# A hybrid block on eight cores: small pieces of VectorE's and ScalarE's work change places, and TensorE multiplies ones in its pauses

## The chip, the cores and the metric

The kernel runs on the 8 cores of one Trainium2 chip, in one launch. Every core does the same program on its own 256 tokens; no core waits for another, so the time is that of the slowest core. The metric is device time in microseconds (us); the time before is 864.88 us, the median of three runs. A core has five engines with an instruction stream each: TensorE (PE, the matrix products), VectorE (DVE), ScalarE (ACT), GpSimd (POOL) and SyncE (SP, here for the transfers). They meet through semaphores only.

## The reference

```python
def reference(x, mem, ...):
    h = rmsnorm(x, norm_mix_pre)
    y = hybrid_mixer(h, ...)                        # one projection, three branches, w_out
    x = x + rmsnorm(y, norm_mix_post)
    y = memory_cross_attention(rmsnorm(x, norm_xa_pre), rmsnorm(mem, norm_mem), w_q, w_kv, w_o)
    x = x + rmsnorm(y, norm_xa_post)
    y = conv_gated_ffn(rmsnorm(x, norm_ffn_pre), w_up, conv_w, conv_b, w_down)
    return x + rmsnorm(y, norm_ffn_post)

def stick_breaking_attention(q, k, v):              # 8 heads of 64, blocks of 128 queries
    log_stay = where(s < t, log_sigmoid(-z), 0)     # z = q k / sqrt(64)
    tail = reverse_cumsum(log_stay) - log_stay
    w = where(s < t, exp(log_sigmoid(z) + tail), 0) # a scan along the keys
    return w @ v

def rg_lru(x, ...):                                 # after a causal convolution of 4 taps
    a = exp(-8 * r * softplus(-lam)); u = sqrt(1 - a * a) * (i * x)
    return scan(h = a * h + u)                      # a scan along the tokens
```

The sequence has 2048 tokens of width 1024, the memory 256 rows. All is fp32.

## The kernel before, in words

Each fp32 product is made of three reduced-precision products (`products`, L171 to L173): a matrix is split into a rounded part "hi" (a cast on ACT) and the rest "lo" (a subtraction on DVE or POOL), and hi×hi, hi×lo and lo×hi are added up in PSUM. So for each operand there is an ACT instruction, then one on DVE or POOL, and then PE may start. A weight matrix is used in units of 128 columns by 1024 rows; `W.hi` casts a unit (L143), `W.lo` makes its rest (L150, on POOL L158), `W.unit` is PE's wait for it.

The program has three stages, in each of which every engine's order is written out by hand.

**Stage one**, `own_projections`, projects the core's own tokens. PE starts with two units whose activations arrive in eight steps k (`h_lo`, made by DVE at L594), and ends with parts of the first keys and values for the attention. The stage ends with a branch on PE (L91 in the trace's waits).

**The attention**, `attention`, goes over the sequence in chunks of 256 tokens, from the core's own chunk backwards in the loop index `it` (0 to 7), for each a slot `s`=0 (the halo rows) and slots 1 to 8 (a head each); three more slots follow. In a slot DVE runs the stick scan (L1253) on what ACT prepared (`sb_leave`, L1146), POOL copies its end (L1050) and takes differences (`sb_take`, L1054), PE turns these (L1398), ACT casts them, DVE makes their rest (L1275), PE applies them to the values (L1411, L1415), and DVE adds the result up (L1285). In the same slots the next chunk's projections run: PE's `part`, ACT's casts (`sb_vs` at L1168), DVE's rests (L1267). The recurrence (`rg_lru`) of earlier chunks is spread over the slots by tables of slots (CONVOLVED, DECAYED, ROOTED, SWEPT): convolution taps L1301, the sweep (scan L1309, two of it, and copy L1312). In the last iteration, it=7, the projections are those of the memory's keys: DVE makes the memory's eight normalized rests (L1240), and a last tile of values is finished there as well.

**After the attention**, `after_attention`, come the memory's values, w_out, the norm behind it, the queries, the cross attention, w_o, the norm behind it, and the feed-forward part of 44 up units and the down product. Behind either norm stands a ramp: PE has nothing to multiply until DVE has normalized the first 128 columns, and then takes the first three units together, k by k, as `J.h_lo` comes (L1517; function `first_three`). `J.average` sums squares by a product with a matrix of ones (L1501, L1557). In the feed-forward part ACT casts the up units between its other work, five ahead of the unit in hand (`F.hi(act, min(u + 5, DOWN + 3))`), and POOL makes the rests of some.

Of the kernel before, what the change touches and what calls it, by code (L numbers as in the profile page):

```python
# [21 lines left out]
P = 128  # L22
# [331 lines left out]
def own_projections(nc, PS, C, A, B, yg_d, sg_d, sg_out):  # L354


    with Place(nc, "own") as S:
# [59 lines left out]
        with nc.Block() as block:  # L417
# [290 lines left out]
            def _(pe):  # L708
# [54 lines left out]

                first = W.unit(pe, P)
# [44 lines left out]
                part(7)  # L809

# [16 lines left out]
def attention(nc, PS, C, A, B, M, decay_d, input_d):  # L827
# [9 lines left out]
    with Place(nc, "sb") as S:  # L837
# [144 lines left out]
        with nc.Block() as block:  # L982
# [90 lines left out]
            def _(act):  # L1073
                nc.scalar.activation(ident_r[:, :], C["ident"][:, :], ACT.Copy)
# [41 lines left out]
                for g in range(len(slots)):  # L1116
# [40 lines left out]
                    if p:  # L1157
                        what, chunk, tile = p
                        bank = passing_bank(p)
                        if what == "m":  # L1160
                            act.wait_ge(W.used, tile + 1)
                            nc.scalar.activation(kth[:, tile], bank[:, 0:MEM], ACT.Copy).then_inc(kv_hi, 1)
                        else:
                            act.wait_ge(projected, his[p])
                        if what == "v":
                            if chunk >= 2:
                                act.wait_ge(applied, upto((chunk - 2) * SLOTS + SLOTS - 1))
                            nc.scalar.activation(vs[chunk % 2][:, tile, :, 0], bank.rearrange("p (h d) -> p h d", d=HD), ACT.Copy)\  # L1168
                                .then_inc(part_hi, 1)
                        elif what == "x":  # L1170
                            if chunk >= 2:
                                act.wait_ge(tapped, (CONV - 1) * (LT * (chunk - 2) + tile + 1))
                            nc.scalar.activation(xr[:, chunk % 2, tile, CONV - 1:CONV - 1 + CH], bank[:, 0:CH], ACT.Copy)\
                                .then_inc(part_hi, 1)
                        elif what == "k":
# [1157 lines left out]
```

## Time and profile before

| What | Value |
| --- | --- |
| Runs of the kernel | 839.62, 875.28, 864.88 us (median 864.88) |
| Profiled execution | 841.6 us, span 840.1 us on core 1, the slowest |
| Spans of the eight cores | 835.3 to 840.1 us |
| Mean granted clock of TensorE | 0.975 (cores 0 and 1) to 0.982 (cores 2 and 5) |
| PE busy | 772.5 us, 92% of the span |
| DVE, ACT, POOL busy | 572.2 us (68%), 488.2 us (58%), 337.5 us (40%) |

The busy shares say which engine has the most work. Where the remaining 8% of PE go is told by the waits, which name for each pause of PE the instruction that ended it. The granted clock is a second thing to look at: 1.00 is 2.4 GHz, 0.50 is 1.2 GHz, and a window with a value in between holds both. In a timeline the start of one matrix product to the start of the next is what a product costs; the duration beside it also holds its way through the array.

### The profile page before, as it was taken

The numbers are of one execution on the slowest core, as the hardware profiler recorded it, in microseconds if no ns is written. First come the engines' busy times: TensorE is split into PE (matmuls) and PEld (weight loads), VectorE is DVE, ScalarE is ACT, GpSimd is POOL, SyncE is SP. The second block draws the span as 40 slices with busy tenths as digits, with TensorE's granted clock in tenths as the row PEclk, the third lists the DMA queues.
The fourth block names the chain that finished last, engine by engine and source line by source line (L and its number), as shares of the span: only waits on it lengthen the run. The fifth ranks groups of instructions, "written<-read, shape, count | busy, mean of one in ns | idle before, by whom it ended". The sixth has DMA issues, their size and how long they took to land. (4 is left out here: it accounts for less than half of the span.)

```text
span 840.1 us, 17940 instructions; the slowest of 8 cores (835.3 to 840.1 us)
## 1 busy us (share of the span) xinstructions
PE 772.5 (92%) x5678; PEld 724.6 (86%) x5678; DVE 572.2 (68%) x952; ACT 488.2 (58%) x903; POOL 337.5 (40%) x393
## 2 busy tenths in 40 slices
PE   4999899999999999999978998899979999999993
PEld 4997798889989798888867888788879999999993
DVE  5648467787887878888778767676666665566332
ACT  5684254766757584756767745464446666666330
POOL 0068352635436272635523200010206788886002
PEclk9999799999999999999989999999999999999997
DMA  8754201002010101001222365422374455676401
GB/s 250 233 142 110 77 1 51 2 1 77 1 51 2 51 1 52 2 12 41 76 76 76 127 181 172 125 86 92 93 242 135 158 178 182 193 225 219 139 1 50
DMA packets 33290, 83.67 MB, mean 100 GB/s; under 512 B 3488, under 2 KB 16928, under 8 KB 33200
## 3 DMA queue, kind: packets, MB, share of 16 engines
q1 hardware_dynamic: 32112, 81.47, 31.8%
q0 software_dynamic: 1088, 1.06, 0.7%
q8 instruction: 49, 0.80, 0.4%
q14 instruction: 41, 0.34, 0.1%
HBM read 79.36 MB, written 2.11 MB: 97 GB/s over the span
## 5 line engine op out<-in xcount | busy, mean ns | idle before, releaser
L171 PE MATMUL PS<-blk_h_hi,all_res_whi 128*128 128x258 f32 x480 | 140.2, 292 | 12.7 <-DVE blk_h_lo L1517 9.2
L173 PE MATMUL PS<-blk_h_hi,all_res_wlo 128*128 128x258 f32 x480 | 137.4, 286 | 0.0
L172 PE MATMUL PS<-blk_h_lo,all_res_whi 128*128 128x258 f32 x480 | 137.3, 286 | 0.0
L1253 DVE TENSOR_TENSOR_SCAN sb_stick<-sb_leave,sb_start 128x514 f32<-128x514 f32 (+1 forms) x71 | 93.1, 1312 | 23.7 <-ACT sb_leave L1146 19.3
L171 PEld LDWEIGHTS PS<-blk_h_hi,all_res_whi 128*128 128x128 f32 x480 | 92.7, 193 | 15.9 <-issue 15.7
L1050 POOL COPY sb_left<-sb_stick 128x2 f32<-128x2 f32 (+1 forms) x71 | 13.1, 184 | 201.8 <-DVE sb_stick L1253 201.8
L172 PEld LDWEIGHTS PS<-blk_h_lo,all_res_whi 128*128 128x128 f32 x480 | 93.2, 194 | 0.2
L173 PEld LDWEIGHTS PS<-blk_h_hi,all_res_wlo 128*128 128x128 f32 x480 | 92.9, 194 | 0.0
L143 ACT ACTIVATE all_res_whi<-all_res_raw 128x1024 fp32r<-128x1024 f32 (+1 forms) x64 | 69.4, 1085 | 28.3 <-PE PS L173 27.6
L171 PE MATMUL PS<-all_h_h,all_res_kw_hi 128*128 128x256 f32 x256 | 74.8, 292 | 2.0 <-ACT sb_u L1096 1.2
L172 PE MATMUL PS<-all_h_h,all_res_kw_hi 128*128 128x256 f32 x256 | 72.4, 283 | 0.0
L173 PE MATMUL PS<-all_h_h,all_res_kw_lo 128*128 128x256 f32 x256 | 72.4, 283 | 0.0
L1054 POOL TENSOR_TENSOR sb_take<-sb_stick 128x512 f32<-128x512 f32 (+1 forms) x71 | 70.8, 997 | 0.4 <-POOL sb_left L1050 0.4
L158 POOL TENSOR_TENSOR all_res_wlo<-all_res_raw_ffn,all_res_whi 128x1024 fp32r<-128x1024 f32 (+1 forms) x24 | 59.3, 2471 | 13.8 <-ACT all_res_whi L143 13.0
L143 ACT ACTIVATE all_res_whi<-all_res_raw_ffn 128x1024 fp32r<-128x1024 f32 (+1 forms) x36 | 41.4, 1149 | 34.4 <-PE PS L173 34.4
L150 DVE TENSOR_TENSOR all_res_wlo<-all_res_raw,all_res_whi 128x1024 fp32r<-128x1024 f32 x40 | 49.4, 1235 | 16.9 <-ACT all_res_whi L143 16.7
L171 PE MATMUL PS<-all_res_vw_hi,all_h_h 128*128 128x512 f32 x128 | 51.5, 402 | 4.0 <-PEq L91 2.8
L171 PEld LDWEIGHTS PS<-all_h_h,all_res_kw_hi 128*128 128x128 f32 x256 | 49.1, 192 | 2.8 <-issue 2.5
L172 PE MATMUL PS<-all_res_vw_lo,all_h_h 128*128 128x512 f32 x128 | 51.0, 399 | 0.0
L173 PE MATMUL PS<-all_res_vw_hi,all_h_h 128*128 128x512 f32 x128 | 50.9, 398 | 0.0
L171 PE MATMUL PS<-tail_big_ah,all_res_whi 128*128 128x256 f32 x176 | 50.8, 289 | 0.0
L173 PE MATMUL PS<-tail_big_ah,all_res_wlo 128*128 128x256 f32 x176 | 49.6, 282 | 0.0
(335 smaller groups left out, 2540.1 us busy)
## 6 DMA issues: line engine op xcount, KB each, us to landing
all_res_raw_ffn<-w_up SPq DMA_DIRECT2D x26, 512.0 KB, 3.6
all_res_raw<-w_up SPq DMA_DIRECT2D x18, 512.0 KB, 3.7
all_res_raw<-w_kv SPq DMA_DIRECT2D x16, 512.0 KB, 3.5
all_x_x<-xT SPq DMA_DIRECT2D x7, 1024.0 KB, 7.3
all_res_raw_ffn<-w_down SPq DMA_DIRECT2D x10, 704.0 KB, 4.9
all_res_raw<-w_down SPq DMA_DIRECT2D x6, 704.0 KB, 5.4
all_res_raw<-w_out SPq DMA_DIRECT2D x8, 512.0 KB, 4.2
all_res_raw<-w_q SPq DMA_DIRECT2D x8, 512.0 KB, 3.5
```

The source lines that it names most:

```text
L143: self.nc.scalar.activation(hi, self.raw[u % self.RAW][:, 0:n], ACT.Copy).then_inc(self.hi_ready, 1)
L150: (ops or self.nc.vector).tensor_tensor(lo, self.raw[u % self.RAW][:, 0:n], f32(hi), ALU.subtract).then_inc(self.ready, 1)
L158: ops.tensor_tensor(lo, self.raw[u % self.RAW][:, 0:n], f32(hi), ALU.subtract).then_inc(self.ready, 1)
L171: nc.tensor.matmul(out, wh, xh, start=start, stop=False)
L172: nc.tensor.matmul(out, wh, xl, start=False, stop=False)
L173: return nc.tensor.matmul(out, wl, xh, start=False, stop=stop)
L1050: nc.gpsimd.tensor_copy(left[0:n, slots[g][1], 0:q].unsqueeze(2), stick[0:n, g % 2, 0:q, 0:1])\
L1054: nc.gpsimd.tensor_tensor(take[0:n, g % 2, 0:q], stick[0:n, g % 2, 0:q, 1:], stick[0:n, g % 2, 0:q, 0:CH], ALU.subtract).then_inc(weighed, 1)
L1253: nc.vector.tensor_tensor_scan(flat(stick[:, g % 2]), flat(leave[:, g % 2]), flat(start), 1.0, ALU.mult, ALU.add)\
```

## The change

Seven edits. (1) A new helper, `idle_products`, issues 128x128 products of ones with ones into a bank that nobody reads then. PE issues 24 of them ahead of its first unit (10 when the ones are there, 14 when the first quarter of the tokens has landed), 5 behind the last part of stage one, and in both ramps 9 ahead and 2 after each of the first four k. (2) The sweep of chunks 1 to 4 moves on DVE from the end of slot 1 to right behind slot 1's stick scan. (3) `clear`, which zeroes four small tiles, moves on DVE from ahead of the stick scan of slot (0, 2) to the end of slot (0, 4). (4) In slot (7, 0), ACT casts the last value tile between the fourth and fifth of the memory's eight casts and no longer behind the gates and the stick's own work; (5) DVE makes that tile's rest, and the rest of the first memory unit, ahead of the memory's eight rests instead of behind them and the halo's scan. (6) ACT casts the up unit of index 8, the ninth, after the third `base` and no longer after the fifth; (7) and the tenth after the fifth instead of the sixth.

```diff
+def idle_products(nc, C, bank, n):
+    for _ in range(n):
+        nc.tensor.matmul(bank[:, 0:P], C["ones"][:, :], C["ones"][:, :], start=True, stop=True)
...
+                pe.wait_ge(made, 2)
+                idle_products(nc, C, PS[:, 7], 10)
+                pe.wait_ge(x_in[0], 16)
+                idle_products(nc, C, PS[:, 7], 14)
                 first = W.unit(pe, P)
...
                 part(6)
                 part(7)
+                idle_products(nc, C, PS[:, 2], 5)
...
+                            if c == NC and k == KD // 2 - 1:
+                                cast_part(part(g))
...
-                    if p:
-                        what, chunk, tile = p
...
+                    if p and (it, s) != (NC - 1, 0):
+                        cast_part(p)
...
+                    if (it, s) == (NC - 1, 0):
+                        W.lo(dve, 1)
+                        rest_part(part(g))
...
-                        if c == NC:
-                            W.lo(dve, 1)
-                    if (it, s) == (0, 2):
-                        clear()
                     if has_unit(g):
...
+                    if s == 1 and chunk_at(SWEPT, g):
+                        sweep(chunk_at(SWEPT, g))
...
-                    c = chunk_at(SWEPT, g)
-                    if c:
...
+                    if (it, s) == (0, 4):
+                        clear()
+                    if s != 1 and chunk_at(SWEPT, g):
+                        sweep(chunk_at(SWEPT, g))
...
+                AHEAD = {2: 9, 4: 10}
...
-                    F.hi(act, min(u + 5, DOWN + 3))
+                    F.hi(act, min(max(u + 5, AHEAD.get(u, 0)), DOWN + 3))
...
                 def first_three(J, W, bank, freed, again):
+                    idle_products(nc, C, again, 9)
...
                         tile(0, k)
                         tile(1, k)
+                        if k < KD // 2:
+                            idle_products(nc, C, again, 2)
```

DVE in slots 1 and 2 of a middle iteration, before and with the change. The first row is slot 1's stick scan, the last slot 2's; `sb_vs` is the value tile's rest, `sb_xc` the convolution's taps, `sb_th` the sweep.

```order
242 L1253 SCALAR_TENSOR_TENSOR sb_stick<-sb_leave,sb_start 128x514
243 L1267 TENSOR_TENSOR sb_vs<-PS,sb_vs 128x8x64
244 L1275 TENSOR_TENSOR sb_wlo<-PS,sb_whi 128x2x16
245 L1285 TENSOR_TENSOR all_h_acc<-PS,all_h_acc 128x2x128
246 L1301 SCALAR_TENSOR_TENSOR sb_xc<-att_xr,columns,sb_xc 128x256 x3
247 L1309 SCALAR_TENSOR_TENSOR sb_th<-sb_r,sb_u 128x256 x2
248 L1312 COPY all_usum<-sb_th 128x2
249 L1253 SCALAR_TENSOR_TENSOR sb_stick<-sb_leave,sb_start 128x514
```

```order
242 L1287 SCALAR_TENSOR_TENSOR sb_stick<-sb_leave,sb_start 128x514
243 L1259 SCALAR_TENSOR_TENSOR sb_th<-sb_r,sb_u 128x256 x2
244 L1262 COPY all_usum<-sb_th 128x2
245 L1250 TENSOR_TENSOR sb_vs<-PS,sb_vs 128x8x64
246 L1304 TENSOR_TENSOR sb_wlo<-PS,sb_whi 128x2x16
247 L1314 TENSOR_TENSOR all_h_acc<-PS,all_h_acc 128x2x128
248 L1330 SCALAR_TENSOR_TENSOR sb_xc<-att_xr,columns,sb_xc 128x256 x3
249 L1287 SCALAR_TENSOR_TENSOR sb_stick<-sb_leave,sb_start 128x514
```

The sweep and its copy now stand between slot 1's stick scan and the value tile's rest, and nothing but the taps is left ahead of slot 2's stick scan.

DVE at the start of the last iteration, before and with the change. The eight rows of `all_h_h` are the memory's rests, the first `all_res_wlo` is the first memory unit's rest, `sb_vs` the last value tile's.

```order
374 L1309 SCALAR_TENSOR_TENSOR sb_th<-sb_r,sb_u 128x256 x2
375 L1312 COPY all_usum<-sb_th 128x2
376 L1240 SCALAR_TENSOR_TENSOR all_h_h<-all_x_x,columns,all_h_h 128x256 x8
377 L150 TENSOR_TENSOR all_res_wlo<-all_res_raw,all_res_whi 128x1024
378 L1253 SCALAR_TENSOR_TENSOR sb_stick<-sb_leave,sb_start 16x257
379 L1267 TENSOR_TENSOR sb_vs<-PS,sb_vs 128x8x64
380 L1275 TENSOR_TENSOR sb_wlo<-PS,sb_whi 128x512
```

```order
374 L1259 SCALAR_TENSOR_TENSOR sb_th<-sb_r,sb_u 128x256 x2
375 L1262 COPY all_usum<-sb_th 128x2
376 L150 TENSOR_TENSOR all_res_wlo<-all_res_raw,all_res_whi 128x1024
377 L1250 TENSOR_TENSOR sb_vs<-PS,sb_vs 128x8x64
378 L1278 SCALAR_TENSOR_TENSOR all_h_h<-all_x_x,columns,all_h_h 128x256 x8
379 L1287 SCALAR_TENSOR_TENSOR sb_stick<-sb_leave,sb_start 16x257
380 L1304 TENSOR_TENSOR sb_wlo<-PS,sb_whi 128x512
```

The unit's rest and the value tile's rest have gone ahead of the memory's eight rests, and the halo's stick scan now follows these directly.

ACT at the start of the feed-forward part, before and with the change. `tail_big_c` from PSUM is a `base` of one up unit, `all_res_whi` from `all_res_raw_ffn` the cast of a later one.

```order
547 L1790 ACTIVATE tail_big_c<-PS,columns 128x256 x2
548 L1779 ACTIVATE tail_big_c<-tail_big_c 128x256
549 L1790 ACTIVATE tail_big_c<-PS,columns 128x256 x2
550 L1783 ACTIVATE tail_big_ah<-PS 128x256
551 L1779 ACTIVATE tail_big_c<-tail_big_c 128x256
552 L1790 ACTIVATE tail_big_c<-PS,columns 128x256
553 L143 ACTIVATE all_res_whi<-all_res_raw_ffn 128x1024
```

```order
548 L1814 ACTIVATE tail_big_c<-PS,columns 128x256 x2
549 L1803 ACTIVATE tail_big_c<-tail_big_c 128x256
550 L1814 ACTIVATE tail_big_c<-PS,columns 128x256
551 L143 ACTIVATE all_res_whi<-all_res_raw_ffn 128x1024
552 L1814 ACTIVATE tail_big_c<-PS,columns 128x256
553 L1807 ACTIVATE tail_big_ah<-PS 128x256
554 L1803 ACTIVATE tail_big_c<-tail_big_c 128x256
```

The ninth unit's cast stands two `base` earlier, and the fourth `base` comes behind it.

## Rows read from the trace of the kernel before

**Rows 1.** PE's waits on core 1: releaser, total us, times, longest us

```profile
PE PS L171 <- DVE blk_h_lo L1517: 9.2, 6, 3.5
PE PS L1398 <- POOL sb_take L1054: 8.3, 6, 2.1
PE PS L171 <- POOL all_res_wlo L158: 1.8, 1, 1.8
```

**Rows 2.** Core 1, windows: PE, PEld, DVE, ACT, POOL busy, PEclk, DMA, GB/s

```profile
17.00:30.00 13.00, 13.00 (x104) 12.47 (x104) 8.99 (x9) 8.55 (x14) 0.00 (x0) 1.00 0.79 241
86.00:94.60 8.60, 8.53 (x26) 6.79 (x27) 1.67 (x4) 2.44 (x3) 3.04 (x7) 0.65 0.23 62
655.30:658.70 3.40, 3.40 (x18) 3.40 (x17) 1.17 (x3) 0.78 (x2) 3.19 (x2) 0.50 0.56 172
```

**Rows 3.** Timeline of core 1, PE and DVE, first units: start, duration, instruction

```profile
11.90 0.55 PE L171 MATMUL PS<-all_h_h,own_w_hi 128*128 128x258 f32 x1 [11.90 <-DVE own_w_lo L150]
20.00 0.28 PE L171 MATMUL PS<-all_h_h,own_w_hi 128*128 128x258 f32 x1
17.03 1.23 DVE L150 TENSOR_TENSOR own_w_lo<-all_mix_early_kk,own_w_hi 128x1024 fp32r<-128x1024 f32 x1 [0.52 <-ACT own_w_hi L143]
```

**Rows 4.** Timeline, value part and next iteration's first scan, core 1, then 5

```profile
86.07 0.77 PE L171 MATMUL PS<-all_res_vw_hi,all_h_h 128*128 128x512 f32 x1 [2.84 <-PEq L91]
138.12 0.68 DVE L1253 TENSOR_TENSOR_SCAN sb_stick<-sb_leave,sb_start 16x257 f32<-16x257 f32 x1
...
85.29 0.47 PE L171 MATMUL PS<-all_res_vw_hi,all_h_h 128*128 128x512 f32 x1 [2.84 <-PEq L91]
132.96 0.68 DVE L1253 TENSOR_TENSOR_SCAN sb_stick<-sb_leave,sb_start 16x257 f32<-16x257 f32 x1
```

**Rows 5.** Timeline of core 1, DVE and POOL ahead of slot (0, 2)'s scan

```profile
98.03 0.27 DVE L1216 MEMSET sb_qhalo<- 128x256 f32 x1
99.56 1.23 DVE L1253 TENSOR_TENSOR_SCAN sb_stick<-sb_leave,sb_start 128x514 f32<-128x514 f32 x1
98.70 0.19 POOL L1029 COPY sb_start<-sb_left 128x2 f32<-128x2 f32 x1
```

**Rows 6.** Timeline of core 1, DVE, POOL and PE around one sweep

```profile
284.73 0.69 DVE L1267 TENSOR_TENSOR sb_vs<-PS,sb_vs 128x512 fp32r<-128x512 f32 x1 [2.21 <-ACT sb_vs L1168]
287.34 1.27 DVE L1309 TENSOR_TENSOR_SCAN sb_th<-sb_r,sb_u 128x256 f32<-128x256 f32 x2
288.95 1.23 DVE L1253 TENSOR_TENSOR_SCAN sb_stick<-sb_leave,sb_start 128x514 f32<-128x514 f32 x1
282.79 1.04 POOL L1054 TENSOR_TENSOR sb_take<-sb_stick 128x512 f32<-128x512 f32 x1
291.74 0.63 PE L1398 MATMUL PS<-ident,sb_take 128*128 128x128 f32 x4 [1.32 <-POOL sb_take L1054]
```

**Rows 7.** Timeline of core 1: a POOL product and a DVE scan that meet

```profile
299.66 1.30 POOL L303 TENSOR_TENSOR att_sq<-att_sq 128x512 f32<-128x512 f32 x1
300.24 1.80 DVE L1253 TENSOR_TENSOR_SCAN sb_stick<-sb_leave,sb_start 128x514 f32<-128x514 f32 x1 [0.28 <-ACT sb_leave L1146]
```

**Rows 8.** Timeline of core 1, DVE and PE in slot (7, 0)

```profile
422.85 3.25 DVE L1240 SCALAR_TENSOR_TENSOR all_h_h<-all_x_x,columns,all_h_h 128x256 fp32r<-128x256 f32 x8
428.78 0.55 PE L171 MATMUL PS<-all_h_h,all_res_whi 128*128 128x256 f32 x1 [3.48 <-DVE sb_vs L1267]
```

**Rows 9.** Timeline of core 1, ACT and POOL: third base, ninth up unit's rest

```profile
647.48 0.56 ACT L1790 ACTIVATE tail_big_c<-PS,columns 128x256 f32<-128x256 f32 x1
652.34 2.38 POOL L158 TENSOR_TENSOR all_res_wlo<-all_res_raw_ffn,all_res_whi 128x1024 fp32r<-128x1024 f32 x1 [3.80 <-ACT all_res_whi L143]
```

**Rows 10.** Timeline of core 1, PE: first ramp's fourth and fifth k, sums of squares

```profile
547.59 0.36 PE L171 MATMUL PS<-blk_h_hi,all_res_whi 128*128 128x258 f32 x1 [1.02 <-DVE blk_h_lo L1517]
548.85 0.36 PE L171 MATMUL PS<-blk_h_hi,all_res_whi 128*128 128x258 f32 x1 [0.31 <-DVE blk_h_lo L1517]
636.48 1.90 PE L1557 MATMUL PS<-blk_sq,ones 128*128 128x258 f32 x8
```

More of the change, by code:

```diff
@@ L1073, in _, with cast_part @@
             def _(act):
+                def cast_part(p):
+                    what, chunk, tile = p
+                    bank = passing_bank(p)
+                    if what == "m":
+                        act.wait_ge(W.used, tile + 1)
+                        nc.scalar.activation(kth[:, tile], bank[:, 0:MEM], ACT.Copy).then_inc(kv_hi, 1)
+                    else:
+                        act.wait_ge(projected, his[p])
+                    if what == "v":
+                        if chunk >= 2:
+                            act.wait_ge(applied, upto((chunk - 2) * SLOTS + SLOTS - 1))
+                        nc.scalar.activation(vs[chunk % 2][:, tile, :, 0], bank.rearrange("p (h d) -> p h d", d=HD), ACT.Copy)\
+                            .then_inc(part_hi, 1)
+                    elif what == "x":
+                        if chunk >= 2:
+                            act.wait_ge(tapped, (CONV - 1) * (LT * (chunk - 2) + tile + 1))
+                        nc.scalar.activation(xr[:, chunk % 2, tile, CONV - 1:CONV - 1 + CH], bank[:, 0:CH], ACT.Copy)\
+                            .then_inc(part_hi, 1)
+                    elif what == "k":
+                        round_keys(nc, B, tile, bank).then_inc(part_hi, 1)
                 nc.scalar.activation(ident_r[:, :], C["ident"][:, :], ACT.Copy)
@@ L1156, in _ @@
                     p = part(g)
-                    if p:
-                        what, chunk, tile = p
[L1159 to L1175, printed above, removed]
-                            round_keys(nc, B, tile, bank).then_inc(part_hi, 1)
+                    if p and (it, s) != (NC - 1, 0):
+                        cast_part(p)
                     p = recur(g, 0)
@@ L1227, in _, with rest_part, sweep @@
                                                    in1=f32(hi[:, k]), op0=ALU.mult, op1=ALU.subtract).then_inc(first_lo, 1)
+                def rest_part(p):
+                    what, chunk, tile = p
+                    dve.wait_ge(part_hi, his[p])
+                    bank = passing_bank(p)
+                    if what == "v":
+                        nc.vector.tensor_tensor(vs[chunk % 2][:, tile, :, 1], bank.rearrange("p (h d) -> p h d", d=HD),
+                                                f32(vs[chunk % 2][:, tile, :, 0]), ALU.subtract).then_inc(part_lo, 1)
+                    else:
+                        rest_keys(nc, B, tile, bank).then_inc(part_lo, 1)
+                def sweep(c):
+                    n = width(c)
+                    dve.wait_ge(fed, c + 1)
+                    for m in range(LT):
+                        nc.vector.tensor_tensor_scan(th[:, m, 0:n], r[:, m, 0:n], u[:, m, 0:n], 0.0, ALU.mult, ALU.add)\
+                            .then_inc(swept, 1)
+                    dve.wait_ge(swept, LT * c)
+                    nc.vector.tensor_copy(B["usum"][:, :, NC - 1 - c:NC - c], th[:, :, n - 1:n]).then_inc(recurred, 1)
                 def bracket(c):
@@ L1261, in _ @@
                             .then_inc(kv_lo, 1)
-                    elif p and p[0] != "x":
-                        what, chunk, tile = p
-                        dve.wait_ge(part_hi, his[p])
-                        bank = passing_bank(p)
-                        if what == "v":
-                            nc.vector.tensor_tensor(vs[chunk % 2][:, tile, :, 1], bank.rearrange("p (h d) -> p h d", d=HD),
-                                                    f32(vs[chunk % 2][:, tile, :, 0]), ALU.subtract).then_inc(part_lo, 1)
-                        else:
-                            rest_keys(nc, B, tile, bank).then_inc(part_lo, 1)
+                    elif p and p[0] != "x" and (it, s) != (NC - 1, 0):
+                        rest_part(p)
                     b = due(g, 1)
```

7 lines of the change are left out of this document (removed).

## The prediction

> **What bounds the kernel now.** I read the view of the cores first: the spans lie between 835.3 and 840.1 us, the two slowest cores have the lowest mean clock, and no core waits for another, so a core that was held up alone sets the time. Then the page's busy shares: PE works 92% of core 1's span, so time is to be won in PE's pauses and in stretches where it multiplies at half its clock, and nowhere else. Third PE's waits on that core, which name what ended each pause [rows 1]: the ramps' rests (9.2 us in six waits), the stick's `sb_take` (8.3 in six), one up unit's rest on POOL (1.8). Last the windows [rows 2] and timelines. The window from 86.0 us has a granted clock of 0.65, thus half of it and full clock mixed; that from 655.3 has 0.50, which is 1.2 GHz, and 17 products in 3.40 us there are 0.20 each, against 104 in 13.0 us, 0.125 each, at full clock. So a pause can cost twice: itself, and the products behind it.
>
> Durations below are those of the one profiled execution, 841.6 us (span 840.1 and 1.5 around it). It lies near the lowest of the three runs and 2.8% under their median of 864.88; the forecast is for an execution like the profiled one.
>
> **The change part by part.**
>
> Ones ahead of the first unit. The first product starts at 11.90, and the third unit at 20.00 [rows 3]. Between them lie two units of 24 products each, 48 in 8.10 us; at 0.125 they are 6.0. The window from 17.0 shows the later pace, so the first 24 took some 5.1 us, 0.21 each, as long as at half clock. If 24 ones have run ahead, the pace is full from the start, and then the third unit waits for its own rest instead: it lies at 17.03 and takes 1.23, to 18.26 [rows 3]. That is 1.7 us before 20.00, and the units behind wait for casts that wait for PE in turn; I take 1.3 us, between 0 and 1.7. The price of the ones: eight products with ones, of 258 columns, took 1.90 us, 0.24 each [rows 10]; so 24 cost at most 5.7 us at full and 11.4 us at half clock, within the 11.9 us in which PE had nothing to do. If the ones and the first tokens need the first 3 us, the worst is 14.4, a delay of 2.5. Both ends go into the range; I take no cost, as the pace on core 1 rose within 5.1 us of work.
>
> Five ones behind stage one. They lie in a pause of 2.84 us that ends with the branch [rows 4], and take 1.2 us, 2.4 at half clock: hidden. What they can bring is the clock behind it. On core 1 the value part starts at 86.07 and the next iteration's first scan at 138.12, 52.05 us later; on core 5 it is 85.29 to 132.96, 47.67 us, after the same pause of 2.84 [rows 4]. The difference of 4.4 us is the clock of 0.65 [rows 2]. The ones leave a pause of about 1.6. After the 1.8 us pause of the up unit the window shows 0.50 [rows 1, 2], so 1.6 is only a little shorter than one that let the clock fall; that core 5 did without loss after 2.84 decides for me: 4.4 us on core 1, bounds 0 and 4.4.
>
> Clearing. It begins at 98.03 and holds slot (0, 2)'s scan until 99.56, whose start values POOL had ready at 98.89 [rows 5]. So the scan, and the longest wait for `sb_take`, 2.1 us [rows 1], can come 0.6 us earlier. At the end of slot (0, 4) it puts off a scan by at most its 1.5 us; PE does not wait for that scan's result now, and I cost it at nothing, bound 1.5.
>
> Sweep. Four times PE waits about 1.3 us for slot 2's `sb_take` [rows 1, 6]: the sweep runs at 287.34 and slot 2's scan can start only at 288.95, so 1.6 us of the sweep and its copy stand ahead of it. In the new place DVE was idle for 2.21 us until 284.73, waiting for the cast of the value tile [rows 6]; the sweep fits, and its inputs were done in the iteration before. Without hindrance the scan comes 1.6 us earlier, and all four waits go: 5.2 us. But POOL's `sb_take` of slot 1 starts at 282.79, with the sweep [rows 6], and the trace has such a meeting: a scan that starts at 300.24, while a POOL product runs from 299.66 to 300.96, takes 1.80 us instead of 1.23 [rows 7, 6]. If sweep and take stand one behind the other, the sweep ends 1.0 us (the take) later, at about 285.1, the value rest moves by some 0.4, the taps with it, and slot 2's scan comes 1.0 to 1.2 us earlier: 0.1 to 0.3 us of each wait are left, 3.9 to 4.8 us gained in place of 5.2. I take 4.6; bounds 3.8 and 5.2, and 0 for a wait that I do not see. The Trainium skill states that meeting as a rule ("SBUF — State Buffer", section "Who interferes with whom"): a DVE instruction with two SBUF inputs and a GpSimd instruction that reads SBUF exclude each other for the whole instruction. By it each sweep here meets each take, and the sum goes by the lower of those values; the 1.80 us agree with it.
>
> Slot (7, 0). DVE's eight rests take 3.25 us from 422.85 and the memory's first product starts at 428.78, after a pause of 3.48 ended by the value tile's rest [rows 8]. With the unit's rest (1.23, as one of its size in [rows 3]) and the tile's (0.69 [rows 6]) put ahead, the chain is 422.85 + 1.23 + 0.69 + 3.25 = 428.0 and PE starts some 0.2 later: 0.6 us. ACT's cast of the tile, moved in among its eight, delays the last four by 0.6, which DVE, then still on the unit's rest, covers. The pause stays near 3, so I expect half clock behind it still. Bounds: −0.5 and 0.6; more if the pause keeps the clock (below).
>
> Ninth and tenth unit. POOL's rest of the ninth runs at 652.34 after 3.80 us of idleness, to 654.72 [rows 9], and PE waits 1.8 us for it [rows 1]. The cast can follow the third base, which ends at 648.04 [rows 9]: about 1.1 us of cast, and POOL is done by 651.5, over a us ahead of PE's need at 652.9. The wait goes, and with it the half clock: 17 products in 3.40 us instead of 2.1 [rows 2], 1.3 us. Together 3.1, bounds 1.8 and 3.1. The fourth base comes behind that cast, 0.3 us later, and nothing waits for it on PE. The tenth is cast as early as the ninth was, one rest of 2.38 behind it on POOL, in time.
>
> Ramps. Nine ones are 2.2 us in a pause of 3.5 [rows 1], hidden. The full clock for the first three k brings nothing: the fourth k waits 1.02 us for DVE's rest at 547.59 in any case, and the fifth 0.31 [rows 10]. Two ones after a k are 0.48; up to the third they lie in those pauses, and after the fourth k 0.48 stand in 0.31: 0 to 0.2 us lost each. I take 0.
>
> Sum on core 1: 1.3 + 4.4 + 0.6 + 4.6 + 0.6 + 3.1 = 14.6, to 841.6 − 14.6 = **827.0 us**. Core 5, without the 4.4: 835.3 − 10.2 + 1.5 = 826.6; the cores draw level.
>
> **The rivals.**
>
> Stage one's clock still falls. For it: the 1.6 us left, and only some cores show the full loss. Core 1 then keeps its 4.4: 831.4.
>
> The sweep gains nothing, as POOL's take for slot 1 comes late by it and PE's turn in slot 1 waits, or another wait takes its place; against it, POOL stands idle for most of that slot. 4.6 come back: 831.6.
>
> The clock stays up in slot (7, 0), or a follow-on in the attention gains too. The 24 products behind the pause are then 0.125 instead of 0.21: 2 us less, with the bounds of the start and the sweep 824.0.
>
> The other side: the ones do not raise the clock, and are paid for. Then the start costs 2.5; in each ramp nine ones at 0.48 end 0.8 late, and each of the first four k is 6 × 0.21 + 2 × 0.48 = 2.2 us where 1.65 (from the pause's end to 547.59, three k) stood, 3.1 to 4.8 late in all; the 4.4 and 1.3 stay lost. 841.6 + 2.5 + 2 × 4.8 − 0.6 − 4.6 − 0.6 − 3.1 = 844.8. The point from which it decides: products behind the ones still 0.21 apart. Against it: behind the eight products with ones of [rows 10] PE goes on at full clock.
>
> That the change does not do what it says: the earlier cast or sweep could wait for data instead; the orders show the new places, so little of it is left, and it ends near 841.
>
> **How the numbers follow.** The forecast has 0.60 (own range 823 to 831), the clock behind stage one 0.12, the sweep 0.10, the faster case 0.11, the other side 0.04, no effect 0.03. The range, 820 to 836, holds the first four with the bounds of their terms (1.7 and 5.2 at the good end; 1.5 for clearing, 0.5 for slot (7, 0) and 1.3 for the up unit at the bad). About 2% is what a measurement of this kernel tells from no change, 16.8 us: below 824.8 lie the faster case and a part of the forecast's own range, 0.25; above 858.4 none of the cases, 0.03 for what I do not see; within, 0.72.
>
> **What would show it.** Start: the third unit at about 18.4. Stage one: on every core 47.7 us from the value part to the next first scan. Sweep: four waits of PE for `sb_take` fewer, and sweep and take stretched or not. Slot (7, 0): first product near 428.2 less the gain so far. Up unit: no wait for POOL's rest, the window's clock 1.00. Ramps: the fourth k's time after the first unchanged. The forecast is wrong if the waits for `sb_take` stay, or if a new releaser stands in PE's waits with over 3 us.

## The result: 826.9 us, and the profile after

| What | Before | After |
| --- | --- | --- |
| Runs | 839.43, 839.62, 864.88, 875.28 us | 826.75, 826.83, 826.97, 826.98 us |
| Profiled execution, its span | 841.6, 840.1 us | 826.97, 825.4 us |
| Spans of the eight cores | 835.3 to 840.1 us | 823.2 to 825.4 us |
| Granted clock, mean of a core | 0.975 to 0.982 | 0.985 to 0.990 |

The ratio is 0.9849, with a 95% interval of 0.9826 to 0.9873: 1.5% faster, less than 2%, and clear of no change. In some executions, whatever the kernel, the cores of one die show a lower clock; 864.88 and 875.28 are two of these, and ratios and times here and below leave them out.

The view of the cores after the change:

```profile
core 1: 824.7 us, clock 0.987
core 2: 825.4 us, clock 0.986
```

Core 1, the slowest before, has given 15.4 us and lies among the others. By stretches of its timeline, in us before and after: to the value part 86.07 and 85.36; from there to the next iteration's halo scan 52.05 and 47.32; the two iterations behind it 93.8 and 93.8; the next four, with a sweep each, 195.2 and 190.3; from the last iteration's halo scan to the first reciprocal behind the attention 67.6 and 65.5; w_out and both ramps 144.9 and 144.8; the feed-forward part up to its down product 99.4 and 95.8; the remainder 89.1 and 89.1, and 12.0 and 12.6 to the end of the span.

PE's waits on core 1 after (total us, times, longest us), against [rows 1]:

```profile
PE PS L171 <- DVE blk_h_lo L1541: 4.6, 4, 1.5
PE PS L171 <- PEq L91: 3.4, 2, 1.7
PE PS L1422 <- POOL sb_take L1065: 2.6, 2, 1.6
PE PS L171 <- DVE own_w_lo L150: 2.5, 3, 0.9
PE PS L171 <- DVE all_h_h L1278: 2.2, 1, 2.2
```

Four waits for `sb_take` are gone and the longest is 1.6 instead of 2.1. No wait for POOL's rest of an up unit is left. The ramps' waits are 4.6 instead of 9.2, but the ramps are no shorter: the ones fill the time. A new releaser of the last iteration's pause, the memory's rests (L1278), stands where the value tile's rest stood [rows 8].

**The sweep.** The same stretch as [rows 6], on core 1 after; DVE, then POOL, then ACT:

```profile
275.62 1.24 DVE L1259 TENSOR_TENSOR_SCAN sb_th<-sb_r,sb_u 128x256 f32<-128x256 f32 x2
276.96 0.91 DVE L1262 COPY all_usum<-sb_th 128x2 f32<-128x2 f32 x1
277.91 0.69 DVE L1250 TENSOR_TENSOR sb_vs<-PS,sb_vs 128x512 fp32r<-128x512 f32 x1
280.52 1.22 DVE L1287 TENSOR_TENSOR_SCAN sb_stick<-sb_leave,sb_start 128x514 f32<-128x514 f32 x1
...
275.82 1.02 POOL L1061 COPY sb_left<-sb_stick 128x2 f32<-128x2 f32 x1 [1.65 <-DVE sb_stick L1287]
276.81 1.03 POOL L1065 TENSOR_TENSOR sb_take<-sb_stick 128x512 f32<-128x512 f32 x1
...
277.21 0.60 ACT L1097 ACTIVATE sb_vs<-PS 128x512 fp32r<-128x512 f32 x1 [3.65 <-PE PS L1440]
```

The meeting is there: POOL's copy of two columns takes 1.02 us, and ends as the sweep does; DVE's copy of two columns takes 0.91, and ends as POOL's take does. The sweep itself takes its 1.24. But the value tile's rest starts at 277.91, behind ACT's cast, which ends at 277.81. So the meeting used only time in which DVE would have waited. From slot 1's scan's end (275.70) to slot 2's scan it is 4.8 us; before, it was 6.4.

**The start** on core 1, against [rows 3]: the third unit, and the rest it waited for.

```profile
18.90 0.36 PE L171 MATMUL PS<-all_h_h,own_w_hi 128*128 128x258 f32 x1 [0.92 <-DVE own_w_lo L150]
17.53 1.23 DVE L150 TENSOR_TENSOR own_w_lo<-all_mix_early_kk,own_w_hi 128x1024 fp32r<-128x1024 f32 x1 [1.40 <-ACT own_w_hi L143]
```

PE is at full pace here, and waits 0.9 us for a rest that came 0.5 later than before. The gain of 1.1 at this unit is 0.7 at the value part, and PE's first product started 1.1 us earlier in this execution (10.82 instead of 11.90). The full pace held on four of the eight cores only. On cores 2 to 5 the first products behind the ones are 0.12 us apart, but from the fourth to the tenth on some 11 to 16 are 0.21 apart again, as without ones. On core 2, one product and the third behind it:

```profile
13.66 0.42 PE L171 MATMUL PS<-all_h_h,own_w_hi 128*128 128x258 f32 x1
14.30 0.42 PE L171 MATMUL PS<-all_h_h,own_w_hi 128*128 128x258 f32 x1
```

**Stage one's end and slot (0, 2).** Windows on core 1: the value part, the stretch to slot (0, 2)'s pause's end, and from there to the next halo scan. Before:

```profile
86.07:94.47 8.40, 8.40 (x24) 6.64 (x25) 1.67 (x4) 2.40 (x3) 3.00 (x7) 0.64 0.23 63
94.47:102.35 7.88, 5.77 (x47) 5.43 (x46) 5.00 (x9) 3.16 (x6) 2.62 (x6) 1.00 0.50 136
102.35:138.12 35.77, 35.77 (x260) 34.09 (x261) 25.49 (x36) 19.91 (x51) 15.62 (x23) 0.95 0.01 1
```

After:

```profile
85.36:90.90 5.54, 5.54 (x25) 4.59 (x26) 1.67 (x4) 2.40 (x3) 3.00 (x7) 1.00 0.29 83
90.90:98.27 7.37, 5.75 (x48) 5.42 (x46) 3.73 (x4) 3.16 (x6) 2.62 (x6) 1.00 0.48 128
98.27:132.68 34.41, 34.41 (x261) 32.62 (x262) 26.79 (x41) 19.92 (x51) 14.88 (x23) 1.00 0.02 7
```

The clock fell twice before, not once: in the value part (0.64; 8.40 us, now 5.54) and again behind slot (0, 2)'s pause of 2.11 us (0.95; 35.77, now 34.41). The first belongs to the five ones, 2.9 us. The second, 1.4, and the 0.5 of the middle row belong to the clearing. Of the eight cores of the kernel before, 0 and 1 show both falls, 4, 6 and 7 only the first, and 2, 3 and 5 none; after the change no core shows either.

**Slot (7, 0)** on core 1, against [rows 8]:

```profile
411.90 1.23 DVE L150 TENSOR_TENSOR all_res_wlo<-all_res_raw,all_res_whi 128x1024 fp32r<-128x1024 f32 x1
413.04 0.69 DVE L1250 TENSOR_TENSOR sb_vs<-PS,sb_vs 128x512 fp32r<-128x512 f32 x1
417.04 0.47 PE L171 MATMUL PS<-all_h_h,all_res_whi 128*128 128x256 f32 x1 [2.22 <-DVE all_h_h L1278]
```

From the sweep copy's end to the memory's first product it is 5.1 us; before it was 5.9.

**The ninth unit** on core 1, against [rows 9]: ACT's cast, POOL's rest, and the window in which PE takes that unit.

```profile
635.49 1.05 ACT L143 ACTIVATE all_res_whi<-all_res_raw_ffn 128x1024 fp32r<-128x1024 f32 x1
636.68 2.41 POOL L158 TENSOR_TENSOR all_res_wlo<-all_res_raw_ffn,all_res_whi 128x1024 fp32r<-128x1024 f32 x1 [0.62 <-ACT all_res_whi L143]
640.00:644.00 4.00, 4.00 (x36) 4.00 (x35) 3.77 (x10) 3.16 (x7) 3.13 (x2) 1.00 0.57 172
```

POOL stands idle for 0.6 us instead of 3.8, PE is busy throughout, and the clock is 1.00.

### The profile page after: what moved, and what is told of

It reads as the page before. It is cut to its first block and busy times, and to the rows that moved or that the text cites. A ratio compares the mean times of both kernels' runs of the same rounds, so it can differ in the third digit from the quotient of the medians.

```text
span 825.4 us, 18194 instructions; the slowest of 8 cores (823.2 to 825.4 us)
## 1 busy us (share of the span) xinstructions
PE 779.6 (94%) x5804; PEld 733.3 (89%) x5804; DVE 573.7 (69%) x952; ACT 487.6 (59%) x903; POOL 341.2 (41%) x393
## 3 DMA queue, kind: packets, MB, share of 16 engines
HBM read 79.36 MB, written 2.11 MB: 99 GB/s over the span
## 5 line engine op out<-in xcount | busy, mean ns | idle before, releaser
L171 PE MATMUL PS<-blk_h_hi,all_res_whi 128*128 128x258 f32 x480 | 138.1, 288 | 6.4 <-DVE blk_h_lo L1541 4.6
L172 PE MATMUL PS<-blk_h_lo,all_res_whi 128*128 128x258 f32 x480 | 135.2, 282 | 0.0
L173 PE MATMUL PS<-blk_h_hi,all_res_wlo 128*128 128x258 f32 x480 | 135.2, 282 | 0.0
L171 PEld LDWEIGHTS PS<-blk_h_hi,all_res_whi 128*128 128x128 f32 x480 | 90.5, 188 | 8.7 <-issue 8.4
L1061 POOL COPY sb_left<-sb_stick 128x2 f32<-128x2 f32 (+1 forms) x71 | 16.5, 232 | 188.0 <-DVE sb_stick L1287 188.0
L172 PEld LDWEIGHTS PS<-blk_h_lo,all_res_whi 128*128 128x128 f32 x480 | 91.0, 189 | 0.2
L173 PEld LDWEIGHTS PS<-blk_h_hi,all_res_wlo 128*128 128x128 f32 x480 | 90.7, 189 | 0.0
L1065 POOL TENSOR_TENSOR sb_take<-sb_stick 128x512 f32<-128x512 f32 (+1 forms) x71 | 72.5, 1022 | 0.4 <-POOL sb_left L1061 0.4
L150 DVE TENSOR_TENSOR all_res_wlo<-all_res_raw,all_res_whi 128x1024 fp32r<-128x1024 f32 x40 | 49.3, 1231 | 20.4 <-ACT all_res_whi L143 20.2
L171 PE MATMUL PS<-all_res_vw_hi,all_h_h 128*128 128x512 f32 x128 | 50.2, 392 | 2.8 <-PEq L91 1.7
L171 PEld LDWEIGHTS PS<-all_h_h,all_res_kw_hi 128*128 128x128 f32 x256 | 48.9, 191 | 2.9 <-issue 2.5
L173 PE MATMUL PS<-all_res_vw_hi,all_h_h 128*128 128x512 f32 x128 | 50.0, 390 | 0.0
```

The source lines that it names most:

```text
L150: (ops or self.nc.vector).tensor_tensor(lo, self.raw[u % self.RAW][:, 0:n], f32(hi), ALU.subtract).then_inc(self.ready, 1)
L1061: nc.gpsimd.tensor_copy(left[0:n, slots[g][1], 0:q].unsqueeze(2), stick[0:n, g % 2, 0:q, 0:1])\
L1065: nc.gpsimd.tensor_tensor(take[0:n, g % 2, 0:q], stick[0:n, g % 2, 0:q, 1:], stick[0:n, g % 2, 0:q, 0:CH], ALU.subtract).then_inc(weighed, 1)
```

## The experiments

Each edit is made to the changed kernel. The runs were made on several chips; the changed kernel takes 826.9 us on the first and 827.96 on another (the control below), so differences are read first from stretches of the trace, and from times only beside the control's chip.

**Without the ones at the start.**

```diff
-                pe.wait_ge(made, 2)
-                idle_products(nc, C, PS[:, 7], 10)
-                pe.wait_ge(x_in[0], 16)
-                idle_products(nc, C, PS[:, 7], 14)
```

> The changed kernel without the 24 products of ones ahead of the first unit. Theory A (the start is bound by the arrival of weights and rests, so the faster products gain little): 826.9 to 827.6 us, the first 24 products about 0.21 us apart on every core, the value part behind stage one at most 0.7 us later. Theory B (the forecast's term holds, the changed kernel only had late transfers): 828.2 us, the third unit 1.3 us or more later than with the ones.

Measured: 827.92 to 828.26 us on another chip than the 826.9, so that the 1.1 between them may be the chip's. The value part starts at 84.7 to 86.1 us (median of the cores 85.5); with the ones 84.3 to 85.8 (median 85.3). So the median core gains 0.1 and the latest one 0.3: theory A in the traces. Without the ones the first 24 products are 0.21 apart on all eight cores.

**Without the five ones behind stage one.**

```diff
-                idle_products(nc, C, PS[:, 2], 5)
```

> The changed kernel without the five products of ones at the end of stage one. Theory A (the five ones keep the clock up behind the branch): the pause is 2.84 us again, some cores show half clock in the value part behind it and need 49 to 52 us to the next iteration's first scan where others need 47.3; the slowest core ends up to 4.4 us later, 829 to 831.3 us. Theory B (the fall on cores 0 and 1 was chance, tied to the phase of the execution): no core shows it, 826.9 us.

Measured: 828.25 to 830.35 us in four executions. A fifth, 838.75, whose cores 6 and 7 show a clock of 0.95 and lose their time only behind the attention, is in the ratio of 0.9885 (0.9842 to 0.9928), and is the one profiled. The pause is 2.84 us again. Five cores need 47.3 to 47.5 us to the next halo scan, three 48.9 to 49.0. The window of core 1's value part:

```profile
85.68:92.83 7.15, 7.15 (x24) 5.71 (x25) 1.67 (x4) 2.40 (x3) 3.01 (x7) 0.76 0.27 71
```

7.15 us instead of 5.54: theory A, with 1.6 instead of the 2.9 of core 1 before. After a pause of the same length the clock fell on three cores and not on five. In the four profiles without the five ones (before, this one, and two below) it fell in the value part on 5, 3, 3 and 4 of eight cores; in the thirteen with them on none, but for cores 6 and 7 of the run without the ramps' ones, which are at a lower clock there together.

**With the clearing ahead of slot (0, 2)'s scan.**

```diff
+                    if (it, s) == (0, 2):
+                        clear()
...
-                    if (it, s) == (0, 4):
-                        clear()
```

> The changed kernel with the clearing ahead of slot (0, 2)'s scan again. Theory A (as the trace of the changed kernel has it): 0.35 us more from the value part to the next iteration's first scan, 47.7 in place of 47.3; 827.2 us. Theory B (the forecast's term): 0.6 us more, 827.5.

Measured: 828.49 to 829.50 us (median 829.24); the changed kernel itself on this chip 827.96. Three of the eight cores need 49.2 us from the value part to the halo scan, the others 47.6 to 47.7. Windows from slot (0, 2)'s pause's end to the halo scan, core 2 and core 0:

```profile
99.86:135.61 35.75, 35.75 (x260) 34.07 (x261) 25.48 (x36) 19.89 (x51) 15.62 (x23) 0.95 0.05 17
99.25:133.45 34.20, 34.20 (x261) 32.56 (x262) 25.47 (x36) 19.90 (x51) 15.62 (x23) 1.00 0.03 9
```

Neither theory. Where the clock stays up, the clearing's old place costs 0.3 (0.5 less pause, against 0.2 in its new place: 34.20 here, 34.41 after). Where it falls behind the pause of 2.11, it costs 1.6 more. The slowest core pays both (1.9), and the median time is 1.3 longer.

**Both undone.** The two edits above together.

> The changed kernel without the five ones behind stage one and with the clearing ahead of slot (0, 2)'s scan. Theory A (two pauses, two separate falls of the clock): each core needs 47.65, 49.2 (one fall) or 50.5 to 52.1 us (both) from the value part to the next iteration's first scan; the slowest core is 3 to 4.5 us later than the control. Theory B (the forecast's: all of the 4.4 us hang on the value part's pause): no core shows a fall in slot (0, 2), at most 50.5 us; 1.5 to 3.2 us later than the control.

Measured: 828.18 to 830.89 us (median 830.23), ratio 0.9875 (0.9857 to 0.9892). In the profile three cores show a fall in the value part (49.2 to 49.3 us), none one in slot (0, 2), the others 47.6 to 47.7. By itself this run fits theory B: no fall in slot (0, 2), and 2.3 us over the control in the median. That a fall there costs time of its own rests on the run before this one and on cores 0 and 1 of the kernel before; that both add up on one core, as on those two, was not seen again. The slowest spans of the other executions (828.4, 829.0, 829.4) are 1.7 to 2.7 us over the profiled one's, and no trace shows by what. Which pause brings a fall differs from core to core and execution to execution, and what decides it stays open.

**Without the ones in the ramps**, and without those between the k alone (the second and third of these lines):

```diff
-                    idle_products(nc, C, again, 9)
...
-                        if k < KD // 2:
-                            idle_products(nc, C, again, 2)
```

> The changed kernel without the ones in both ramps. Theory A (the ramps are bound by VectorE's rests from the fourth k on): 826.9 us, within 0.3; the first three k at 0.21 us a product, the fourth k at the same distance from the ramp's first as before. Theory B (the ones cost 0.2 us in each ramp): 826.5. Theory C (the clock that they hold is worth something behind the third k): 827.5 or more.

Measured: 827.31 us in one execution alone. The profile is of another one (841.61 us, cores 6 and 7 at a clock of 0.95); of its cores 0 to 5 four need 51.0 us over the first ramp's stretch, and 81.7 to 81.8 over the second's; two need 52.5 and 82.7 to 82.8. It didn't settle the time, so the second kernel was made.

> The changed kernel without the two ones after each of the first four k of both ramps, the nine ahead left in. Theory A (the nine alone keep the clock up): 826.9 us, every core 51.0 and 81.8 us over the two stretches with a ramp. Theory B (the pauses of 1.2 and 0.3 us at the fourth and fifth k bring a second fall if nothing fills them): on some cores 52.0 to 52.5 and 82.8 us, 827.9 to 829 us. Theory C (they cost 0.2 us each): 826.5.

Measured: 828.24 to 829.89 us (median 829.70), 1.7 over the 827.96 of the same chip. Five of the eight cores need 52.5 and 82.8 to 83.0 us, the other three 51.0 and 81.8: theory B. A window behind the first ramp's fifth k, on core 1 (which lost) and core 0 (which didn't):

```profile
538.00:542.00 4.00, 4.00 (x23) 4.00 (x23) 2.29 (x6) 1.64 (x4) 1.08 (x2) 0.57 0.03 7
538.00:542.00 4.00, 4.00 (x35) 4.00 (x35) 1.44 (x4) 1.42 (x5) 1.93 (x4) 1.00 0.02 4
```

The first three k are at full clock on both. Core 1's fall comes later, at the fifth k, after pauses of 0.3, 0.3, 1.4 and 0.3 us, and it falls on products that set the end: 23 in 4 us instead of 35. Core 0 has the same pauses and no fall. With the nine ones ahead, it is this fall that the two ones after a k keep away: the changed kernel has it on no core. That the two bring anything over a ramp with no ones at all is not shown: the kernel before, and the one without any ones below, have 51.0 and 81.8 to 82.0 us on all sixteen cores.

**The sweep at the end of slot 1.**

```diff
-                    if s == 1 and chunk_at(SWEPT, g):
-                        sweep(chunk_at(SWEPT, g))
...
-                    if s != 1 and chunk_at(SWEPT, g):
+                    if chunk_at(SWEPT, g):
                         sweep(chunk_at(SWEPT, g))
```

> The changed kernel with the four sweeps at the end of slot 1 again. Theory A (the whole wait was removed; sweep and POOL's take did meet, but in time that VectorE had spare): 832.3 us, 5.4 more, with four waits of 1.3 us for sb_take back on each core. Theory B (the meeting cost 0.1 to 0.3 us an iteration, as the forecast had it): 831.5 us.

Measured: 832.69 to 833.07 us. Four iterations on core 1 are 1.37, 1.33, 1.39 and 1.37 us longer, 5.5 together; PE's waits on that core:

```profile
PE PS L1420 <- POOL sb_take L1065: 7.8, 6, 1.6
```

7.8 us in six instead of 2.6 in two: theory A.

**The ninth and tenth casts back.**

```diff
-                    F.hi(act, min(max(u + 5, AHEAD.get(u, 0)), DOWN + 3))
+                    F.hi(act, min(u + 5, DOWN + 3))
```

> The changed kernel with the ninth and tenth up unit's casts where they were. Theory A (the wait for POOL's rest and the half clock behind it are one loss): 830.4 us, 3.5 more; PE waits 1.8 us for POOL's rest again and the products behind it are 0.21 us apart. Theory B (the clock there fell by chance of the execution): 828.7 us, the wait alone, with full clock behind it.

Measured: 830.38 to 831.39 us. PE's wait on core 0, and a window behind it:

```profile
PE PS L171 <- POOL all_res_wlo L158: 1.8, 1, 1.8
643.00:646.00 3.00, 2.37 (x13) 2.40 (x14) 2.14 (x6) 1.75 (x3) 2.75 (x2) 0.69 0.53 146
```

The feed-forward stretch is 99.3 to 99.4 us on six cores (3.5 more) and 97.85 on cores 2 and 4, which have the wait without a loss of clock (2.1 more): theory A on the slowest core.

**The last value tile back.**

```diff
-                            if c == NC and k == KD // 2 - 1:
-                                cast_part(part(g))
...
-                    if (it, s) == (NC - 1, 0):
-                        W.lo(dve, 1)
-                        rest_part(part(g))
...
+                        if c == NC:
+                            W.lo(dve, 1)
```

(The conditions that skipped them in their old places go too.)

> The changed kernel with the last value tile's cast and rest, and the first memory unit's rest, where they were. Theory A (VectorE's chain ahead of the memory's first product is shorter by the halo's scan alone): 827.5 us, 0.6 more, the pause ahead of the memory's first product 3.3 us in place of 2.7. Theory B (the shorter pause also saves some of the half clock behind it): 828 to 828.5 us. From the iteration's first scan to the first product no theory expects a gain beyond 1.5.

Measured: 827.89 to 828.65 us. The pause is 3.48 us on core 0, as in [rows 8], against 2.69 there in the changed kernel. From the halo scan of it=6 to the first reciprocal it is 119.3 and 119.5 us on cores 0 and 2 but 117.3 and 117.4 on 3 and 7; with the tile moved 118.0 on core 0, 118.9 on core 2. The clock fell behind this pause on all of them (0.50 from 418.4 to 422.4 us on core 0, 0.57 from 418 to 422 on core 3). What cores 3 and 7 kept is the clock at the attention's end: it is 1.00 there from 478 to 481 us on core 3, 0.52 from 477.5 to 480.5 on core 0. Theory A's 0.6 is there, and the falls are worth more than that; the times can't tell the two apart.

**No ones at all**: start, stage one and ramps together, the moves kept.

> The changed kernel without any product of ones, thus the moves alone. Theory A (the parts add up): the moves take 5.5 (sweep), 3.5 (ninth unit), 0.6 (slot (7, 0)) and 0.4 (clearing) from a kernel before of 840.3: 830.3 us. Theory B (the ones support one another, a fall in one place sets the phase for the next): 832 us or more. Theory C (on the slowest core only one of the falls counts): 828.5.

Measured: 828.89 to 830.22 us (median 829.73), on the chip where the changed kernel takes 827.96 and the kernel before 841.6 (median). So the moves alone bring 11.9 us and all the ones together 1.8. That is nearest to theory A. Four of the eight cores show a fall in the value part. On core 7, the slowest, it is as long as on core 1 before:

```profile
85.80:94.20 8.40, 8.40 (x25) 6.66 (x26) 1.67 (x4) 2.40 (x3) 3.01 (x7) 0.64 0.26 62
```

No core loses anything in the ramps (51.0 and 81.8 to 82.0 us on all eight). Taking away the two ones after a k alone had cost 1.7 on this chip, as much as taking away all, but it is another loss: that of a ramp with nine ones and none between the k, which here does not arise. So of all the ones, the five behind stage one are those whose gain shows in the traces of this kernel.

**The changed kernel, on that chip.**

> The changed kernel itself, beside the other two on one chip. Every theory: 826.8 to 828 us, every core 47.3 us from the value part to the next iteration's first scan.

Measured: 827.96 and 827.97 us; all cores 47.3 to 47.4 us in the stretch. Three cores reach the value part only at 86.9 to 87.4 us, the others at 85.2 to 85.8; the slowest, core 4, is one of the three. The time is 1.1 over the first chip's.

**More ones: ahead of the memory's first unit.**

```diff
-                    bank, (wh, wl) = take_bank(p), W.unit(pe, P)
+                    bank = take_bank(p)
+                    if p[2] == 0:
+                        idle_products(nc, C, bank, 9)
+                    wh, wl = W.unit(pe, P)
```

> The changed kernel with nine more products of ones, ahead of the memory's first unit in the last iteration's slot 1, in the pause of 2.2 to 2.7 us. Theory A (the half clock behind that pause comes from the pause): the first unit's 24 products are 0.12 apart in place of 0.21, 2 us less: 824.9 us. Theory B (the products of ones do not count for the clock there, or VectorE and ScalarE set the pace behind it): 826.9 us or 0.3 more.

Measured: 825.68 and 826.47 us, on a chip without a run of the changed kernel beside it; so it was run again.

> The changed kernel with nine ones ahead of the memory's first unit. Theory A (2 us from the pause's clock reach the end): 1.5 to 2 us under the control. Theory B (w_out's weights arrive no earlier, so PE waits for them instead, and the start's arrivals decide): within 0.7 us of the control.

Measured: 825.41 to 826.57 us (median 826.08), 1.9 under the changed kernel on the same chip; ratio to before 0.9822 (0.9807 to 0.9838). On core 1, the ones and the first product behind them, and the window 417 to 420 us:

```profile
414.89 2.17 PE L179 MATMUL PS<-ones 128*128 128x128 f32 x18
417.75 0.35 PE L171 MATMUL PS<-all_h_h,all_res_whi 128*128 128x256 f32 x1 [0.69 <-DVE all_h_h L1278]
417.00:420.00 3.00, 2.31 (x20) 2.28 (x20) 3.00 (x6) 0.45 (x2) 1.67 (x2) 1.00 0.01 3
```

The same window of the changed kernel there, core 1:

```profile
417.00:420.00 3.00, 2.93 (x14) 2.96 (x15) 2.56 (x4) 0.00 (x0) 2.35 (x3) 0.50 0.01 3
```

Theory A: the clock is 1.00 instead of 0.50, and the 2 us reach the end. The nine ones are 18 records in 2.17 us, 0.24 each.

**Still more.** The same, with five ones at the end of the attention, and with twenty in place of fourteen at the start or without these:

```diff
                         .then_inc(folded, 1)
+                idle_products(nc, C, PS[:, 6], 5)
```

> The changed kernel with the nine ones of the run before this, five more at the end of the attention ahead of its branch, and twenty in place of fourteen at the start, so that they reach nearer to the first product. Theory A (each pause of 1.6 us or more costs the clock behind it): 822.5 us; the memory values behind the branch 0.12 a product in place of 0.21 (2 us), the slowest core's start 0.4 earlier. Theory B (the start's ones now delay the first product): 825.3 us, with the first product later than the rest that it waited for.

Measured: 827.40 and 827.46 us. Six cores end at 822.0 to 823.3, but core 0's last activations came 2.6 us later at the start than core 1's (value part at 87.8), and cores 5 and 7 lost their clock elsewhere, at 445 to 450 us.

> The changed kernel with nine ones ahead of the memory's first unit and five at the end of the attention, the start as it is in the changed kernel (14). Theory A (what was seen on most cores of the last two runs holds for the slowest core): from the last iteration's first scan to the first reciprocal behind the attention 63.9 us instead of 65.5 to 66.6, then 11.8 instead of 12.1; 824.0 to 824.5 us. Theory B (the slowest core is decided by the start's arrivals, which differ by over 1 us from core to core and execution to execution): 825.5 or more in most executions.

Measured: 826.11 to 827.62 us (median 827.29), ratio 0.9834 (0.9813 to 0.9854). Four cores have the expected 63.9 and 11.8 us, but the slowest, core 5, 65.4 and 13.2. The 1.5 more in the first is another fall of the clock: it is 0.57 there from 446 to 450 us, and 1.00 on core 1. The 1.4 in the second begin at a cast that waits for its weights:

```profile
489.17 1.06 ACT L143 ACTIVATE all_res_whi<-all_res_raw 128x1024 fp32r<-128x1024 f32 x1 [3.48 <-DMA all_res_raw<-w_kv]
```

On core 5 of the changed kernel that cast starts at 486.05 and waits for nothing. PE is no earlier on this core than there (first reciprocal at 482.99 and 483.02 us), so the transfer came later; by what stays open. PE's wait for a rest at the end of this stretch is 1.7 us instead of 0.6. Theory B in its outcome, by another fall and another wait than it named. Of the versions tried, the one with nine ones ahead of the memory's first unit is the fastest.

## Why the prediction was right or wrong

The forecast was 827.0 us, and the profiled execution took 826.97, 14.6 us less than the one of before, which is the forecast's sum. But that agreement is luck: two errors of some 3 to 4 us cancel. The forecast gave the ones 5.7 us (1.3 and 4.4) and the moves 8.9. On one chip the moves brought 11.9 and the ones 1.8.

- **The five ones, 4.4 us: the step that failed.** The forecast laid the whole difference of 52.05 and 47.67 [rows 4] to the window of 0.65 [rows 2]. The windows ended at 94.6 and the difference went on: 2.9 us are the value part's and 1.5 a second fall behind slot (0, 2)'s pause, which the clearing's place made 2.11 us long. A window from 100 to 107 would have shown it: its clock is 0.76. So the term holds a part of what the clearing's move brings. And what one core had lost was put down as the kernel's: without any ones the value part took 1.6 us more on three cores and 2.9 on one, and the median time is only 1.8 longer.
- **The clearing, 0.6: too small by the same step.** The pause is shorter by 0.5. Its new place, costed at nothing, takes 0.2. On a core whose clock falls there the move is worth 1.9.
- **The sweep, 4.6: mis-sized, 5.5 measured.** The full wait went. The forecast added the sweep with its copy (1.6 us) and the take (1.0) one behind the other, 2.6 us for which the 2.21 of idle time [rows 6] have no room, and so moved the value tile's rest by 0.4. In the trace the sweep goes first, the take starts as it ends, and the copy ends with the take: 2.17 us from slot 1's scan's end (275.70) to the copy's end (277.87), and the rest waits for ACT's cast either way. The rule of the Trainium skill ("SBUF — State Buffer", section "Who interferes with whom"), that a DVE instruction with two SBUF inputs and a GpSimd instruction that reads SBUF exclude each other for their whole length, is borne out by POOL's copy, which took 1.02 us and ended with the sweep's scans. DVE's copy of 0.91 us has one SBUF input, and is not the case that this sentence names. The time went by neither, as neither copy was waited for.
- **Ramps, 0: right.** The fourth k comes when DVE lets it, and the first three gain nothing: 51.0 and 81.7 to 81.9 us with the ones, 51.0 and 81.8 to 82.0 on all cores of the kernel before and of the one without any ones. What the forecast did not see is that the nine ones need the two between the k: without these the clock fell at the fifth k on five of eight cores, for 1.5 us in the first ramp and 1.0 to 1.3 in the second. Why two cores of six lost the same without either stays open.
- **The start, 1.3: a second step that failed.** 0.7 on core 1 of the two profiled executions, 0.1 on the median core beside the kernel without these ones. "The pace is full from the start" held on four of eight cores; on the others the products are 0.21 apart again after the first few, which the forecast had named as the sign of the other side. Where it held, the third unit waits for its rest on three cores of the four, as forecast, but on core 1 that came at 18.76 and not at 18.26. PE's first product, too, moved between the two executions, by 1.1 us earlier to 0.5 later from core to core.
- **The ninth unit, 3.1: the mechanism right,** 3.5 on the trace: 2.1 on cores that have the wait alone, not 1.8, and 1.4 more where the clock fell too, not 1.3. **Slot (7, 0), 0.6: right** in the chain (0.8 on core 1), and the half clock behind it stayed, as forecast.
- **The base and the bounds.** Against the median shown, 864.88, 827 is 4.4% less; the measured change is 1.5%, because 864.88 is one of the two runs left out above. As a change from the time shown, the forecast was nearly three times too large; as a sum from the 841.6, by which it went and said so, it was not. It gave 0.72 to "within 2%", which the result is, but 16.8 us was far too wide for what can be told: the changed kernel's four runs lie within 0.3 us, and the interval ends at 0.9873.
- **The rivals.** That stage one's clock still falls and that the sweep gains nothing did not come. That the ones don't raise the clock came in part, at the start of four cores. The clock stayed up in slot (7, 0) only with the nine ones that the changed kernel doesn't have.

## What to carry to other kernels

Follow a difference between cores through the whole stretch in which it arises, window by window, before it is laid to one cause: two falls of the clock, in two places, looked like one. Of a set of edits, time the moves and the fillers apart on one chip; a sum can be right with its terms wrong. What an instruction loses by meeting another is free up to the idle time that stood behind it, and two instructions that meet can end together, so don't add their times one behind the other without a row that shows it. A filler in one place can need another behind it, so compare with no filler at all, too.

## What was not expected of the hardware

The same pause lets TensorE's clock fall to 1.2 GHz on some cores and not on others of the same execution: behind 2.84 us on three of eight without the five ones, behind 2.11 us on three of eight with the clearing back, and behind 1.4 and 0.3 us in succession on five of eight in the ramps. So the worth of a shorter pause is a chance on each core. An estimate: without the five ones 15 of 32 cores fell in the value part; if each falls by itself and as often, fewer than one execution in a hundred has no such core among its eight. Products of ones ahead of a stretch do not always hold the clock, either: at the start the pace fell again on four of eight cores. A DVE copy of two columns, with one input in SBUF, took 0.91 us instead of 0.17 while POOL took differences of an SBUF tile.
